# Context rotation, turn of heads and attention of the first gather stage, placed in its second phase behind the search

## The chip, the core and the metric

The kernel runs on one core of one Trainium2 chip. Its engines work side by side, each through its own list of instructions in order: TensorE (PE in the profile; PEld is its weight load), VectorE (DVE), ScalarE (ACT), GpSimd (POOL) and SyncE (SP), and 16 DMA engines that carry the transfers which SP and POOL issue. They meet by semaphores. The metric is the device time of one execution in microseconds (us); lower is better. The kernel before takes 3634.66 us, the median of three runs (3633.17 to 3636.91).

## What is computed

The reference is two blocks of two layers each over 256 tokens of width 1024, all in float32. The change lies in layer 0 of the first block, which handles two streams, the latent tokens and the context tokens, 256 each. Cut to what matters here, for the context:

```python
f, p, q, k, v, gates = split_proj(hc @ w_in[l])
qc, kc = rmsnorm(qc, q_norm[l]), rmsnorm(kc, k_norm[l])          # context: no rotary angles
yac = attend(qc, kc, vc) @ attn_proj[l]                           # softmax attention, 8 heads, 2 key heads
ctx = ctx + m_ctx[2] * merge(yfc, ypc, yac, gates_c, w_out[l])    # sum of three gated branches @ w_out

# peer(h): per token, 8 heads of 16 experts out of 128 * 128
q = (xc @ wq)                                                     # queries
s = einsum(q, sub_keys)                                           # 2 x 128 scores a head
s1, i1 = top_k(s[:, :, 0], 16); s2, i2 = top_k(s[:, :, 1], 16)
top, pos = top_k(s1[:, None] + s2[None, :], 16)                   # 16 picks a head
g = softmax(top)
a = gelu(dot(u_tab[picks], xc))                                   # first table: 128 rows of 1024 a token
out = sum(g * a * v_tab[picks])                                   # second table: 128 rows of 1024 a token
```

## The kernel before, in words

Tokens lie on the 128 partitions, so each stream has two token tiles; tiles 0 and 1 are the latents, 2 and 3 the context. Each token picks 128 experts (`PICKS`). A "row" of the kernel's `RowWork` is one pick for all 128 tokens of a tile: POOL issues an indirect DMA (`issue_row`, L2512) that brings 128 x 1024 numbers into one of ten slots (`ROWS`). A row of the first table (u) is multiplied with the kept token row and summed by one VectorE instruction at L2424. A row of the second table (v) is added to an accumulator in PSUM: VectorE does the upper 512 columns (L2429 for the first, L2432 for the others), TensorE the lower 512 (L2474) by a diagonal matrix that ScalarE writes (L2458). POOL issues a row when VectorE, and for a second-table row also TensorE, has finished with what was in its slot.

The layers have three gather stages. Each handles two token tiles and so has 512 rows in four phases of 128: first table and second table of one tile, then the same of the next. This text counts the rows of the first stage from 0 to 511. It gathers for the latents: rows 0 to 127 are first-table rows and 128 to 255 second-table rows of tile 0, rows 256 to 383 and 384 to 511 the same of tile 1. Tile 1's picks must be written before row 256 can be gathered.

Beside the rows a gather stage hosts "guests", other stages of the program which have nothing to do with the rows. The list that is handed to `experts_stage` (L2537) sets their order, and it is an order written out by hand: each guest stands with a pair of paces, microseconds of its own work per first-table row and per second-table row, and a limit of rows. A guest's VectorE code yields at many places with an amount of work in microseconds; `advance` (L2374) adds it to what is owed and puts so many row instructions there. A small pace means many rows around little guest work. Numbers in the list alone (`begun[0]`, `PICKS`) mean: do rows up to that one. A limit of `2 * PICKS` means that no row from 256 on is done while this guest runs; then the guest goes on without rows between. TensorE and ScalarE put their parts of the rows at the matching places (`run_guest`, L473), TensorE three rows behind (`BEHIND`). At the end of each guest the three engines meet (`meet`, L479): each drains and waits for the other two.

The guests that matter here, in the order of before:
- `topk_stage(0, 1)` (L2265): the search for tile 1. `search_work` (L2144) finds the 16 best by MAX, MAX_INDEX and MATCH_REPLACE; the index work (`places`, L2179, and L2296 and L2302) turns positions into picks; then the softmax of the picks.
- `mix_context_last(0)` (L2668), four stages: `rotate_stage` (L1428, work at L1432 to 1491) norms and gains the context's queries and keys; `turn_heads` (L2597) transposes them on TensorE (L1094) and ScalarE copies them out (L1121); `first_attention` (L2610) runs `pair_attention` (L1493) over eight pairs of heads: scores on TensorE (L1564), negated maximum on VectorE (L1653), exponential on ScalarE (L1682), reciprocal on VectorE (L1618), scaling on ScalarE (L1666), transposes on TensorE (L1580), copy on ScalarE (L1691), values on TensorE (L1598), copy (L1670); `merge_stage(.., "last")` (L1891) multiplies by the gate and branch weights (L1926, L1937) and adds on VectorE (L1976, L1982).
- `to_keys(0, 1)` (L2690), five stages: transposes, the product with `w_out` (L1272), norm, transposes, and `keys_stage` (L2004), which has the first part of the search for the context's first tile within it.
- `topk_stage(0, 2)`: the index work and the softmax of that search.

Weights come in blocks through three ring slots; SP issues the load of the next block at L370 when a slot has been released.

## Time and profile before

| what | value |
|---|---|
| median of three runs | 3634.66 us |
| the profiled execution | 3647.38 us |
| its span in the trace | 3645.6 us |
| TensorE busy | 2707.6 us, 74% |
| VectorE busy | 2481.7 us, 68% |
| ScalarE busy | 809.6 us, 22% |
| GpSimd busy | 1677.4 us, 46% |
| gathers (queue of POOL) | 849.45 MB |
| loads by SP's queue | 235.12 MB |

All times of the trace count from the start of the span. A busy share is an average over stages with different limits, so the stages are read one by one: the first gather stage lies between 451 and 1263 us, and its rows from 128 on begin at 665.3, those from 256 on at 838.6 and those from 384 on at 1080.9. A wait names the engine that waits, the instruction that waits, and what came last before it could start; DVEq, ACTq and PEq are the sequencers of the engines, which show up where engines meet.

### The profile page before, as it was taken

The numbers are of one execution on the slowest core, as the hardware profiler recorded it, in microseconds if no ns is written. First come the engines' busy times: TensorE is split into PE (matmuls) and PEld (weight loads), VectorE is DVE, ScalarE is ACT, GpSimd is POOL, SyncE is SP. The second block draws the span as 40 slices with busy tenths as digits, with TensorE's granted clock in tenths as the row PEclk, the third lists the DMA queues.
The fourth block names the chain that finished last, engine by engine and source line by source line (L and its number), as shares of the span: only waits on it lengthen the run. The fifth ranks groups of instructions, "written<-read, shape, count | busy, mean of one in ns | idle before, by whom it ended". The sixth has DMA issues, their size and how long they took to land. (4 is left out here: it accounts for less than half of the span.)

```text
span 3645.6 us, 31121 instructions
## 1 busy us (share of the span) xinstructions
PE 2707.6 (74%) x8701; PEld 1388.5 (38%) x8701; DVE 2481.7 (68%) x5504; ACT 809.6 (22%) x2039; POOL 1677.4 (46%) x1722
## 2 busy tenths in 40 slices
PE   7988768685787767783087886188608899999998
PEld 3555633123372233221022473032202265566555
DVE  3665877888787687979955558887896536424543
ACT  2242300232113210220033431023003203310341
POOL 1332555675447665776775336667677500000000
PEclk9998879896889978896599888589859999999999
DMA  7444599998999999998999449999999853234322
GB/s 275 173 147 159 191 375 403 382 408 316 363 356 385 388 381 404 409 409 335 410 409 346 171 172 369 407 393 408 407 409 409 350 189 133 100 132 151 134 93 75
DMA packets 353334, 1086.56 MB, mean 298 GB/s; under 512 B 32656, under 2 KB 41356, under 8 KB 352012
## 3 DMA queue, kind: packets, MB, share of 16 engines
q0 software_dynamic: 232592, 849.45, 59.9%
q1 hardware_dynamic: 120572, 235.12, 18.1%
q8 instruction: 73, 1.20, 0.1%
q14 instruction: 97, 0.79, 0.1%
HBM read 1080.21 MB, written 4.24 MB: 297 GB/s over the span
## 5 line engine op out<-in xcount | busy, mean ns | idle before, releaser
L2458 ACT ACTIVATE heads<-common,dots 128x128 f32<-128x128 f32 x768 | 291.3, 399 | 662.6 <-PE psum L2474 504.1
L2424 DVE SCALAR_TENSOR_TENSOR lent<-lent,psum 128x1024 f32<-128x1024 f32 x274 | 326.1, 1218 | 42.2 <-DMA lent<-in_peer_u_dram,picks_u 28.8
L1272 PE MATMUL psum<-ring,turned 128*128 128x512 f32 (+1 forms) x800 | 330.0, 574 | 24.1 <-DVEq L482 6.6
L2514 POOL DMA_INDIRECT lent<-in_peer_u_dram,picks_u x274 | 258.5, 943 | 167.2 <-DVE lent L2424 113.0
L2474 PE MATMUL psum<-proj,heads 128*128 128x512 f32 x374 | 207.9, 648 | 147.2 <-ACT heads L2458 119.6
L2474 PE MATMUL psum<-lent,heads 128*128 128x512 f32 x524 | 285.1, 637 | 39.2 <-DMA lent<-in_peer_v_dram,picks_u 25.0
L2514 POOL DMA_INDIRECT lent<-in_peer_v_dram,picks_u x262 | 253.6, 968 | 102.0 <-issue 44.4
L1926 PE MATMUL psum<-ring,turned 128*128 128x512 f32 x512 | 237.2, 623 | 42.1 <-DVEq L482 17.6
L2432 DVE SCALAR_TENSOR_TENSOR psum<-lent,dots,psum 128x512 f32<-128x512 f32 x262 | 197.8, 755 | 89.2 <-DMA lent<-in_peer_v_dram,picks_u 79.0
L2424 DVE SCALAR_TENSOR_TENSOR proj<-proj,psum 128x1024 f32<-128x1024 f32 x195 | 233.6, 1218 | 30.4 <-DMA proj<-in_peer_u_dram,picks_u 26.8
L2474 PE MATMUL psum<-turned,heads 128*128 128x512 f32 x258 | 143.7, 646 | 147.8 <-ACT heads L2458 129.7
L2514 POOL DMA_INDIRECT proj<-in_peer_u_dram,picks_u x195 | 182.7, 937 | 107.7 <-DVE proj L2424 76.7
L1272 PEld LDWEIGHTS psum<-ring,turned 128*128 128x128 f32 x800 | 156.0, 196 | 194.3 <-issue 173.4
L2514 POOL DMA_INDIRECT proj<-in_peer_v_dram,picks_u x187 | 176.3, 943 | 68.9 <-issue 29.4
L2432 DVE SCALAR_TENSOR_TENSOR psum<-proj,dots,psum 128x512 f32<-128x512 f32 x186 | 140.3, 754 | 69.9 <-DMA proj<-in_peer_v_dram,picks_u 63.4
L884 POOL TENSOR_TENSOR gate_rows<-proj,gate_rows 128x512 f32<-128x512 f32 x60 | 80.7, 1345 | 227.8 <-ACT proj L866 224.4
L2424 DVE SCALAR_TENSOR_TENSOR turned<-turned,psum 128x1024 f32<-128x1024 f32 x135 | 161.8, 1218 | 23.7 <-DMA turned<-in_peer_u_dram,picks_u 18.3
L2474 PE MATMUL psum<-heads 128*128 128x512 f32 x130 | 74.7, 658 | 136.6 <-ACT heads L2458 127.9
L2474 PEld LDWEIGHTS psum<-lent,heads 128*128 128x128 f32 x524 | 82.8, 190 | 239.5 <-DMA lent<-in_peer_v_dram,picks_u 206.8
L2514 POOL DMA_INDIRECT turned<-in_peer_u_dram,picks_u x135 | 129.1, 957 | 95.9 <-DVE turned L2424 54.1
L2474 PEld LDWEIGHTS psum<-proj,heads 128*128 128x128 f32 x374 | 60.3, 193 | 291.0 <-DMA proj<-in_peer_v_dram,picks_u 150.1
L1926 PEld LDWEIGHTS psum<-ring,turned 128*128 128x128 f32 x512 | 101.1, 200 | 175.2 <-issue 147.1
(403 smaller groups left out, 5275.4 us busy)
## 6 DMA issues: line engine op xcount, KB each, us to landing
ring<-in_w_in_dram SPq DMA_DIRECT2D x37, 2048.0 KB, 9.8
proj<-in_ada_w_dram POOLq DMA_DIRECT2D x20, 1024.0 KB, 5.8
heads<-in_ada_w_dram POOLq DMA_DIRECT2D x20, 1024.0 KB, 6.0
ring<-in_peer_wq_dram SPq DMA_DIRECT2D x10, 2048.0 KB, 8.1
lent<-in_w_in_dram SPq DMA_DIRECT2D x9, 2048.0 KB, 8.7
ring<-in_w_out_dram SPq DMA_DIRECT2D x9, 2048.0 KB, 8.6
lent<-in_w_out_dram SPq DMA_DIRECT2D x5, 2048.0 KB, 7.8
ring<-in_w_mk_dram SPq DMA_DIRECT2D x4, 2048.0 KB, 14.3
```

Source lines behind the costliest of these rows:

```text
L884: pool.tensor_tensor(out=acc, in0=self.weights(self.row_pool), in1=acc, op=ALU.add)\
L1272: mm = pe.matmul(psum[:, b % nb, 0:cols], lhs(k, it), w[:, kk, :], start=k == 0, stop=k == k_total - 1)
L1926: mm = pe.matmul(psum[:, 2 * ((q + i) % deep), :], turned_s[place][:, k, i * P:i * P + P], w[:, k, :], start=k == 0, stop=k == KD - 1)
L2424: dve.scalar_tensor_tensor(out=src, in0=src, scalar=1.0, in1=kept_row, op0=ALU.mult, op1=ALU.mult, accum_out=weight).then_inc(rows_used.se ...
L2432: dve.scalar_tensor_tensor(out=acc, in0=part, scalar=weight, in1=acc, op0=ALU.mult, op1=ALU.add)\
L2458: act.activation(diags[n % DIAGS], ident, ACT.Copy, scale=dots[:, j:j + 1]).then_inc(diag_ready.sem, 1)
L2474: pe.matmul(kept_row[:, 0:512], diags[n % DIAGS], row_slot(r)[:, 0:512], start=j == 0, stop=j == PICKS - 1).then_inc(pe_rows.sem, 1)
L2514: pool.indirect_dma_start(out=row_slot(r), out_offset=None, in_=tables_dram[which], in_offset=bass.IndirectOffsetOnAxis(ap=picks_u[:, t, j ...
```

## The change

Of the four stages of `mix_context_last(0)` the first three (rotation, turn of heads, attention) get the limit `2 * PICKS`, so that they stand among the second-table rows 128 to 255, behind the search. The fourth, the last merge, stays with `to_keys(0, 1)` and the limit of the whole stage. The search for tile 1 gets another pace among second-table rows: 0.75 us of its own work per row in place of 0.4. The paces of the other guests, 1.6 and 1.0, are as before.

```diff
-        experts_stage(0, gate_row(0, 0), [begun[0]] + beside([lambda: probabilities(0), lambda: expert_gates(range(2))] + mix_context_first(0), wide) + [PICKS] + search(0, 1)
-                      + beside(mix_context_last(0) + to_keys(0, 1), (1.6, 1.0))
+        experts_stage(0, gate_row(0, 0), [begun[0]] + beside([lambda: probabilities(0), lambda: expert_gates(range(2))] + mix_context_first(0), wide) + [PICKS]
+                      + beside([lambda: topk_stage(0, 1)], (0.4, 0.75), 2 * PICKS)
+                      + beside(mix_context_last(0)[:3], (1.6, 1.0), 2 * PICKS)
+                      + beside(mix_context_last(0)[3:] + to_keys(0, 1), (1.6, 1.0))
                       + beside([lambda: topk_stage(0, 2)], (0.4, 0.6)), follows=1)
```

What the paces do to the order of instructions is told by the lists of each engine. Counted in rows on VectorE's list, the guests stand as follows:

| guest | rows before | rows now |
|---|---|---|
| search for tile 1, with softmax | 128 to 240 | 128 to 188 |
| rotation of tiles 2 and 3 | 245 to 258 | 193 to 208 |
| attention | 260 to 288 | 214 to 256 |
| merge | 298 to 313 | 266 to 281 |
| product with `w_out` | 320 to 333 | 288 to 301 |
| search within the keys' stage | 355 to 386 | 323 to 353 |
| index work and softmax for tile 2 | 386 to 414 | 353 to 391 |

From row 512 on the lists are the same.

VectorE at the middle of attention, before (L2424 are first-table rows; L1653 maxima and L1618 reciprocals of attention):

```order
L1653 TENSOR_REDUCE soft<-psum 128x1
L1618 RECIPROCAL soft<-soft 128x1 x2
L2424 SCALAR_TENSOR_TENSOR lent,dots<-lent,psum 128x1024 x2
L1653 TENSOR_REDUCE soft<-psum 128x1
L2424 SCALAR_TENSOR_TENSOR turned,dots<-turned,psum 128x1024 x2
L1653 TENSOR_REDUCE soft<-psum 128x1
L1618 RECIPROCAL soft<-soft 128x1 x2
```

The end of attention now, with the store of the tile (L2505, L2506) and the next kept row (L2403):

```order
L1653 TENSOR_REDUCE soft<-psum 128x1
L2432 SCALAR_TENSOR_TENSOR psum<-lent,dots,psum 128x512 x3
L1653 TENSOR_REDUCE soft<-psum 128x1
L1618 RECIPROCAL soft<-soft 128x1 x2
L2432 SCALAR_TENSOR_TENSOR psum<-lent,dots,psum 128x512
L2432 SCALAR_TENSOR_TENSOR psum<-turned,dots,psum 128x512 x2
L2505 TENSOR_TENSOR psum<-psum,gate_rows 128x1024
L2506 TENSOR_TENSOR stream<-psum,stream 128x1024
L1653 TENSOR_REDUCE soft<-psum 128x1 x2
L1618 RECIPROCAL soft<-soft 128x1 x2
L488 UNCONDITIONAL_BRANCH
L2403 COPY psum<-mixed 128x1024
```

Between two maxima stand three second-table rows now, where two first-table rows, or one, stood before; the last pair's maxima and reciprocals have none between them.

TensorE at the middle of attention now (L1564 scores, L1580 transposes, L1598 values, L2474 second-table rows; before, no L2474 stood here, since first-table rows have no part on TensorE):

```order
L1564 MATMUL psum<-heads 128x128 x4
L2474 MATMUL psum<-mixed,heads 128x512
L2474 MATMUL psum<-lent,heads 128x512 x2
L1580 MATMUL psum<-common,proj 128x128 x4
L1598 MATMUL psum<-proj 64x128 x4
L2474 MATMUL psum<-lent,heads 128x512 x2
L2474 MATMUL psum<-turned,heads 128x512
L1564 MATMUL psum<-heads 128x128 x4
```

Three rows stand between the scores and the transposes, and three or fewer in front of the next scores.

VectorE at the start of the index work for tile 2 (L2193, L2183 and on), before:

```order
L488 UNCONDITIONAL_BRANCH
L2193 SCALAR_TENSOR_TENSOR heads<-heads,common 128x256
L2432 SCALAR_TENSOR_TENSOR psum<-proj,dots,psum 128x512 x2
L2183 TENSOR_SCALAR heads<-heads 128x128
L2184 TENSOR_SCALAR heads<-heads 128x128
```

and now:

```order
L488 UNCONDITIONAL_BRANCH
L2193 SCALAR_TENSOR_TENSOR heads<-heads,common 128x256
L2424 SCALAR_TENSOR_TENSOR lent,dots<-lent,psum 128x1024
L2424 SCALAR_TENSOR_TENSOR turned,dots<-turned,psum 128x1024 x2
L2183 TENSOR_SCALAR heads<-heads 128x128
```

It has come from among second-table rows to among first-table rows.

## Rows read from the trace of the kernel before

**Rows 1.** the page: the span
```profile
span 3645.6 us, 31121 instructions
```

**Rows 2.** stretches: busy (count) of PE, PEld, DVE, ACT, POOL; clock, DMA, GB/s
```profile
665.30:815.10 149.80, 129.79 (x234) 38.16 (x234) 130.00 (x346) 47.70 (x126) 110.10 (x115) 0.97 1.01 398
815.10:838.60 23.50, 12.92 (x24) 3.27 (x22) 21.45 (x47) 1.60 (x4) 16.15 (x16) 0.86 1.01 399
838.60:896.10 57.50, 29.60 (x170) 20.10 (x170) 45.41 (x99) 22.96 (x76) 29.97 (x32) 0.50 0.85 302
896.10:1080.90 184.80, 148.99 (x550) 98.99 (x550) 148.90 (x379) 27.89 (x66) 89.00 (x95) 0.89 0.98 369
1080.90:1094.10 13.20, 11.31 (x62) 9.81 (x62) 9.51 (x54) 3.22 (x13) 1.26 (x2) 0.74 0.38 122
1094.10:1132.30 38.20, 27.11 (x56) 9.65 (x56) 34.90 (x55) 10.26 (x31) 28.28 (x29) 0.95 1.00 386
1132.30:1263.00 130.70, 108.99 (x196) 30.57 (x196) 78.10 (x104) 38.44 (x98) 90.71 (x97) 0.98 1.01 399
```

**Rows 3.** timeline of VectorE, rows of both kinds (start, us, instruction, idle before)
```profile
847.68 1.21 DVE L2424 SCALAR_TENSOR_TENSOR lent<-lent,psum 128x1024 f32<-128x1024 f32 x1
...
848.82 1.22 DVE L2424 SCALAR_TENSOR_TENSOR lent<-lent,psum 128x1024 f32<-128x1024 f32 x1
...
1127.84 3.33 DVE L2432 SCALAR_TENSOR_TENSOR psum<-lent,dots,psum 128x512 f32<-128x512 f32 x4
```

**Rows 4.** waits of VectorE from 665.3 to 815.1 (us in total, times, longest)
```profile
DVE psum L2432 <- DMA lent<-in_peer_v_dram,picks_u: 3.4, 7, 0.5
...
DVE psum L2432 <- DVEq L482: 0.4, 1, 0.4
```

**Rows 5.** timeline of VectorE, rotation of the third token tile and end of the phase
```profile
815.15 0.82 DVE L1455 TENSOR_TENSOR proj<-proj 128x640 f32<-128x640 f32 x1
...
820.25 0.69 DVE L1464 TENSOR_TENSOR proj<-proj,head_gain 128x512 f32<-128x512 f32 x1
...
837.38 1.22 DVE L2506 TENSOR_TENSOR stream<-psum,stream 128x1024 f32<-128x1024 f32 x1
```

**Rows 6.** groups of VectorE from 838.6 to 896.1 (busy, mean ns, idle before)
```profile
L1653 DVE TENSOR_REDUCE soft<-psum 128x1 f32<-128x256 f32 x16 | 6.7, 420 | 0.1
L2424 DVE SCALAR_TENSOR_TENSOR mixed<-mixed,psum 128x1024 f32<-128x1024 f32 x3 | 3.6, 1217 | 2.0 <-ACTq L482 2.0
...
L1618 DVE RECIPROCAL soft<-soft 128x1 f32<-128x1 f32 x16 | 2.5, 158 | 4.5 <-ACT proj L1682 4.5
```

**Rows 7.** waits of TensorE from 838.6 to 896.1
```profile
PE psum L1580 <- ACT proj L1666: 17.3, 8, 2.7
```

**Rows 8.** timeline of TensorE, second-table rows with a backlog and paced by DMA
```profile
1139.82 3.17 PE L2474 MATMUL psum<-lent,heads 128*128 128x512 f32 x7
...
1156.04 1.12 PE L2474 MATMUL psum<-lent,heads 128*128 128x512 f32 x2 [0.15 <-DMA lent<-in_peer_v_dram,picks_u]
```

**Rows 9.** waits of VectorE from 896.1 to 1080.9
```profile
DVE proj L1976 <- PE psum L1937: 13.4, 2, 8.0
...
DVE heads L2424 <- ACTq L482: 5.1, 1, 5.1
```

**Rows 10.** timeline of TensorE, the first two gate products of the merge
```profile
896.14 15.96 PE L1926 MATMUL psum<-ring,turned 128*128 128x512 f32 x32 [0.60 <-ACTq L482]
...
921.31 14.00 PE L1926 MATMUL psum<-ring,turned 128*128 128x512 f32 x32 [2.34 <-DMA ring<-in_w_in_dram]
```

**Rows 11.** waits of VectorE from 1080.9 to 1132.3
```profile
DVE heads L2193 <- PEq L482: 3.5, 1, 3.5
```

**Rows 12.** timeline of VectorE in the stretch that waits for DMA
```profile
1156.02 0.76 DVE L2432 SCALAR_TENSOR_TENSOR psum<-lent,dots,psum 128x512 f32<-128x512 f32 x1 [0.52 <-DMA lent<-in_peer_v_dram,picks_u]
```

**Rows 13.** timeline of the SyncE queue, loads of the weight blocks that follow
```profile
1063.26 28.43 SPq L370 DMA_DIRECT2D ring<-in_w_in_dram  x2
```

**Rows 14.** the rows that are gathered: issue to landing
```profile
DMA to landing us min/median/max: 4.0/11.7/24.8
```

## The prediction

> **What bounds the kernel now.** I read the page first and took from it only the span, 3645.6 us [rows 1]; the profiled execution took 3647.38 us, 1.8 us more than its span and 12.7 us more than the median of 3634.66 us. The change touches only the first of the three gather stages, so a table by stretches comes next [rows 2]. What a reader is to see there is that no engine is the bound of the whole stage; the DMA column and the VectorE column take turns. I call the 512 gathered rows of the stage by number: rows 0 to 127 are of the first table and rows 128 to 255 of the second, both for tile 0; rows 256 to 383 and 384 to 511 the same for tile 1. The three phases at issue run from 665.3 to 838.6 (173.3 us), to 1080.9 (242.3 us) and to 1263.0 (182.1 us), 597.7 us together.
>
> In the phase of rows 128 to 255 the gathers run at 398 and 399 GB/s [rows 2], and VectorE waits only 11.0 us for all causes in its first 149.8 us (six rows of waits, first and last shown) [rows 4]. Both are nearly full. In the phase of rows 256 to 383 the transfer falls to 302 GB/s while rotation's rest, turn of heads and attention stand in it, and to 369 behind them; at the seam to the last phase it is 122 [rows 2]. From 1132.3 on, VectorE waits 0.52 us before each row of 0.76 us [rows 12], so there a row costs 1.28 us and DMA alone is the bound. The time of the three phases is thus the transfer's time plus what the transfer stands still because VectorE frees the ten row slots too late.
>
> **The price of a row.** Four rows of the second table, one behind the other, take 3.33 us, the last of them 0.76: 0.857 us from start to start [rows 3]. A row of the first table costs 1.14 from start to start, by the starts 847.68 and 848.82 [rows 3].
>
> **Phase of rows 128 to 255, before 173.3 us.** The order lists show what moves. Search with its softmax ended at row 240 and now ends at 188; rotation began at 245 and now at 193; attention stood at 260 to 288 and now at 214 to 256. So nearly all of rotation was in this phase already, and what really enters is turn of heads and attention, while search is packed in half the rows.
>
> A. Search and the rows up to 193. Before, 149.8 us less 11.0 of waits less 117 rows x 0.857 = 100.3 leaves 38.5 us of search. Now 65 rows x 0.857 = 55.7, plus 38.5, plus 0.4 for the meeting of the engines behind it: 94.6 us. DMA would need 65 x 1.28 = 83, so here VectorE becomes the bound.
> B. Rotation, 15 rows: 12.9, and two tiles at 5.8 (815.15 to 820.94) [rows 5] plus 0.3 each for the keys' gain: 25.1 us.
> C. Turn of heads, 3 rows: 2.6, and the wait at its meeting, 2.0 before [rows 6]; TensorE and ScalarE must now finish second-table rows first, so I take 2.9: 5.5 us.
> D. Attention, 45 rows. VectorE's own lower bound: 45 x 0.857 = 38.6, plus 6.7 and 2.5 for the maxima and reciprocals, plus 4.5 of waiting for the exponentials [rows 6]: 52.3 us. TensorE's part in turn of heads and attention was 29.60 us at a granted clock of 0.50, the 1.2 GHz level [rows 2]; at the level of the second-table phases, 0.97, it is about 14.8. Its rows cost 3.17/7 x 2 = 0.9 us with a backlog and 1.12 when paced [rows 8]; with 1.12, 45 x 1.12 + 14.8 = 65.2 us is the upper bound. In the new order list TensorE has three rows between the scores and the transposes of each pair, so its earlier wait for ScalarE, 17.3 us in eight times [rows 7], should be filled by row work. I take 56, nearer the end at which a backlog exists, since VectorE has fallen behind DMA in A and B.
> E. The store of the tile, two instructions of 1.22 [rows 5], 2.5 us; the last pair's reciprocals, which now have no row between them because the limit at row 256 is reached, 1.5; the meeting behind attention, 5.1 as before [rows 9]: 9.1 us.
> Sum 94.6 + 25.1 + 5.5 + 56 + 9.1 = 190.3 us: 17.0 lost. By the ends of D it is 186.6 to 199.5.
>
> **Phase of rows 256 to 383, before 242.3 us.** The 57.5 us with its 32 rows [rows 2] go. The stages from the merge to the key search keep their rows, 32 earlier: what took 184.8 us for 96 rows before stands at rows 256 to 351 with the same waits, among them 13.4 us for TensorE's branch products [rows 9]. The copy of the kept row falls in the first of these waits (8.0 us) and costs nothing; without that cover it would be 1.2. The first gate product took 15.96 us and the second 14.00 [rows 10]; the first began behind a stretch at clock 0.50. TensorE now comes from second-table rows, so I take 2.0 off.
> The Trainium skill, TensorE: Matmul & The Clock Gate, section on the HAM clock gate, says that the array is throttled by default and that activity releases it; the trace agrees as far as 0.50 at 29.60 us busy in 57.5 against 0.97 at 129.79 in 149.8 [rows 2]. Without the rule's help in D, that is with 29.6 instead of 14.8 us, the upper bound there would be 80; without it at the merge the 2.0 us would stay.
> Rows 352 to 383 then get what stood at rows 384 to 414: 32 x 1.14 = 36.5; the rest of the key search, 13.2 less two rows (1.7) less the 3.5 wait = 8.0 us; that 3.5 us meeting [rows 11]; and the last search's index work, 38.2 less 28 rows x 0.857 = 14.2, less 1.5 for the activation weights that belong to rows and less 1.9 that still falls behind row 384 = 10.8. Sum 58.8 us, against 41 for 32 rows by DMA and some 10 for the two weight loads that stood at 1063 to 1092 [rows 13]: VectorE-bound, slots full at the end.
> 184.8 - 2.0 + 58.8 = 241.6: 0.7 gained. I hold it to within 5 us.
>
> **Phase of rows 384 to 511, before 182.1 us.** Nothing but 1.9 us of guest work is left, so the phase is DMA's. It starts with ten rows landed. The eleventh is issued when the first slot comes free (0.9) and lands no sooner than 4.0 us later [rows 14]; 117 more follow at 1.28 [rows 12]: 149.8, in all 154.7, then one row's work and the store, 3.3: 158 us, 24.1 gained. If the full slots bring nothing, it is 128 x 1.28 + 2.5 = 166.3, 15.8 gained; before, two weight loads and a late start stood between full slots and DMA's pace, which now lie in the phase ahead. The other end is 154.
>
> **Sum.** +17.0 - 0.7 - 24.1 = -7.8 us, 3639.6 in terms of the profiled execution and 3626.9 in terms of the median. What is given up in one phase is nearly what is won two phases on; the same instructions run in both kernels but for a few branches. VectorE's share is no argument; how full the slots are at each seam is.
>
> **Rivals.** (1) The credit of the full slots is not cashed, the last phase takes 166.3: +17.0 - 0.7 - 15.8 = +0.5, 3635. For it: before, VectorE stood at row 386 with full slots at 1094.1 and was back at DMA's pace some 50 us later with little to show. Against it: two loads and the index work lay in those 50 us.
> (2) Slower. In attention every row needs ScalarE's diagonal and TensorE's product, and both engines work in order, so the three engines' chain does not overlap with rows. Then D is 65.2 + 17.3 = 82.5 [rows 2, 7, 8], the phase 216.8, and the total +43.5 - 0.7 - 24.1 = +18.7: 3653. It decides from D above 63.8 us, where gain and loss are equal. For it: the 2.3 us waits of each pair are of this chain, and ScalarE's diagonals are new beside it. Against it: the three rows between scores and transposes.
> (3) Better. VectorE alone paces D at 52.3 and the seams go well: +13.3 - 3 - 28 = -17.7, 3617. For it: TensorE's 0.9 us per row with a backlog.
> (4) The clock stays at 1.2 GHz in attention. Rows then cost 1.8 on TensorE and D is 45 x 1.8 + 29.6 = 110.6: the phase 244.9, in all +46.8, 3681. Only the meetings, 2 to 5 us each, speak for it. By the skill's page named above this needs idle time on TensorE, and the meetings alone would have to supply it.
>
> **How the numbers follow.** The forecast holds 0.42, (1) 0.25, (2) 0.15, (3) 0.16, (4) 0.02. The likeliest one's own range, from the bounds of D, of the middle phase and of the last, is 3617 to 3643. For 8 in 10 I reach half way to (2) and past (3): 3613 to 3645. About 0.2%, 7.3 us, is what a measurement of this kernel tells from no change. The forecast lies at that line: half of it counts as faster, nearly half as the same and 0.02 as slower. With (3) that gives faster 0.16 + 0.21 = 0.37, and as the ends of D lean to the lower one I raise it to 0.41; the same is (1) and the rest of the forecast, 0.40; slower is (2), (4) and the forecast's tail, 0.19.
>
> **What the profile after would show.** Right: the phase of rows 128 to 255 at about 190 us and hardly any VectorE wait for DMA in it; attention in 56 us for its 45 rows with TensorE's clock near 1.0; the first gate product of the merge near 14 us; rows 256 to 383 at 242 us; rows 384 to 511 at 158 us, with VectorE waiting for DMA from about row 400 on. Wrong: a wait of VectorE for scores or exponentials above 1 us per pair (rival 2); a last phase of 166 us (rival 1); or a phase of rows 256 to 383 that moved by more than 5 us, which no step here accounts for. The later stages should keep their lengths to a microsecond or two; if they do not, my sum rests on the wrong part of the kernel.

## The result, and the profile of the changed kernel

| | before | changed |
|---|---|---|
| median | 3635.94 us (36 runs, 3629.96 to 3646.32) | 3641.43 us (36 runs, 3629.47 to 3651.3) |
| ratio to before | | 1.0013, 95% interval 1.0007 to 1.0018 |
| profiled execution | 3647.38 us, span 3645.6 | 3638.76 us, span 3636.9 |

The changed kernel is slower by 0.13%, some 4.7 us by the ratio (5.5 between the medians), where 7.8 us less were forecast. The two profiled executions lie the other way round, since one execution scatters by more than that. So the stage is read by marks on VectorE instead: the stage's kept row (L2403), the first MAX of the search (L2136, row 128), the next kept row (L2403, row 256), the first second-table row of tile 1 (L2429, row 384), and the L2403 that follows the stage. Each kernel was profiled twice, the second time as a run of its own (c1 and c2 below).

| us between marks | rows 0-127 | 128-255 | 256-383 | 384-511 | stage |
|---|---|---|---|---|---|
| before | 213.9 | 173.3 | 242.9 | 179.6 | 809.6 |
| before again | 213.7 | 174.2 | 242.2 | 179.8 | 810.0 |
| changed | 213.3 | 193.4 | 240.1 | 166.0 | 812.8 |
| changed again | 213.8 | 192.6 | 236.6 | 166.9 | 809.9 |
| forecast of the change | | 190.3 | 241.6 | 158 | |

Two executions of the changed kernel differ by 2.9 us in the stage, nearly all of it in rows 256 to 383. By the mean of two, the three phases together got 1.8 us longer, against 4.7 us by the ratio of many runs. The other 3 us or so are not located: what lies behind the stage took 2384.5 and 2377.9 us of the span before and 2374.3 and 2384.4 us after, a scatter of up to 10 us in which they can't be seen. (The forecast wanted the later stages to keep their lengths to a microsecond or two; single executions can't show that.)

The stretches of the changed kernel, cut at the steps of the forecast (busy and count of PE, PEld, DVE, ACT, POOL; granted clock, DMA share, GB/s). They answer to [rows 2]:

```profile
663.01:759.70 96.69, 70.92 (x125) 23.49 (x126) 90.76 (x295) 25.82 (x71) 61.45 (x63) 0.89 0.95 347
759.70:784.40 24.70, 18.08 (x37) 6.54 (x35) 22.29 (x50) 4.42 (x11) 15.86 (x18) 0.91 0.96 356
784.40:793.70 9.30, 8.56 (x28) 4.98 (x29) 4.50 (x8) 3.38 (x10) 4.76 (x6) 0.73 0.87 297
793.70:845.40 51.70, 47.89 (x196) 22.81 (x195) 37.11 (x71) 29.76 (x101) 39.02 (x42) 1.00 1.01 398
845.40:856.42 11.02, 6.70 (x44) 3.82 (x42) 3.56 (x8) 3.79 (x13) 3.16 (x4) 0.75 0.93 371
856.42:1050.00 193.58, 155.81 (x608) 105.58 (x608) 158.03 (x427) 30.31 (x76) 90.88 (x97) 0.89 0.98 368
1050.00:1096.57 46.57, 0.00 (x0) 0.00 (x0) 45.92 (x80) 0.30 (x2) 30.39 (x30) 0.50 0.92 322
1096.57:1118.85 22.28, 19.45 (x38) 8.15 (x38) 19.31 (x36) 9.36 (x28) 14.29 (x16) 0.84 0.95 343
1118.85:1262.58 143.73, 122.81 (x219) 32.47 (x218) 84.81 (x112) 40.98 (x103) 103.99 (x111) 1.00 1.03 409
```

The last column is the one that matters. In the last stretch, where nothing but rows is left, the transfer runs at 409 GB/s; that is its pace. Search and rotation now stand among 80 rows and the transfer falls to 347 and 356 GB/s, where before it had 398 [rows 2]. Attention runs at 398 and with TensorE's clock at 1.00 instead of 0.50. And in the 46.6 us before row 384, with the last search's index work in them, VectorE is busy for 45.9 and the transfer gets 322.

A ledger follows from that. For each stretch the time that the transfer stood still, or lost by running slower, is counted as its length x (1 - GB/s / 409). The three phases of before, in the same columns:

```profile
665.33:838.64 173.31, 142.71 (x256) 41.42 (x256) 151.43 (x392) 49.31 (x130) 126.22 (x130) 0.95 1.01 398
838.64:1081.52 242.88, 178.59 (x720) 119.09 (x720) 194.90 (x478) 50.85 (x142) 118.97 (x127) 0.80 0.95 353
1081.52:1261.08 179.56, 147.41 (x314) 50.03 (x314) 120.31 (x208) 51.93 (x141) 120.25 (x126) 0.96 0.96 376
```

and of the changed kernel:

```profile
663.01:856.42 193.41, 152.15 (x426) 61.63 (x426) 158.22 (x426) 67.17 (x206) 124.24 (x130) 0.91 0.96 360
856.42:1096.57 240.15, 155.81 (x608) 105.58 (x608) 203.95 (x506) 30.61 (x78) 121.27 (x127) 0.81 0.97 359
1096.57:1262.58 166.01, 142.26 (x256) 40.62 (x256) 104.12 (x147) 50.34 (x130) 118.29 (x127) 0.98 1.02 400
```

| standing still, us | 128-255 | 256-383 | 384-511 | sum | phases less sum |
|---|---|---|---|---|---|
| before | 4.7 | 33.3 | 14.5 | 52.5 | 543.3 |
| before again | 5.5 | 32.6 | 14.5 | 52.6 | 543.7 |
| changed | 23.2 | 29.4 | 3.7 | 56.3 | 543.3 |
| changed again | 22.6 | 25.5 | 4.1 | 52.2 | 543.9 |

The last column is the bytes moved, divided by 409 GB/s. It is the same in all of them because the same bytes are moved (222.3 MB before, 222.5 now, of which 201 MB are rows and 20.97 MB weight loads), so its agreement is no evidence for anything; the use of the ledger is that it books the rest by phase. By the means of two profiled executions the transfer stands still 17.8 us more in the second phase, 5.5 less in the third, 10.6 less in the fourth. The phases also trade bytes: before, one weight load of 2.10 MB, 5.1 us of transfer, lay in the last phase and 18.88 MB in the third; now all 20.97 MB lie in the third. So 5.1 us of the last phase's gain are a load that went to the phase ahead.

### The profile page after: what moved, and what is told of

Read it like the earlier page. It is cut to its first block and busy times, and to the rows that moved or that the text cites. A ratio compares the mean times of both kernels' runs of the same rounds, so it can differ in the third digit from the quotient of the medians.

```text
span 3636.9 us, 31125 instructions
## 1 busy us (share of the span) xinstructions
PE 2677.1 (74%) x8701; PEld 1379.1 (38%) x8701; DVE 2480.8 (68%) x5504; ACT 805.6 (22%) x2039; POOL 1675.3 (46%) x1722
## 5 line engine op out<-in xcount | busy, mean ns | idle before, releaser
L2424 DVE SCALAR_TENSOR_TENSOR lent<-lent,psum 128x1024 f32<-128x1024 f32 x274 | 325.9, 1219 | 45.7 <-DMA lent<-in_peer_u_dram,picks_u 29.6
L1272 PE MATMUL psum<-ring,turned 128*128 128x512 f32 (+1 forms) x800 | 327.9, 571 | 22.7 <-DVEq L482 6.4
L2514 POOL DMA_INDIRECT lent<-in_peer_u_dram,picks_u x274 | 257.9, 941 | 173.3 <-DVE lent L2424 117.3
L2474 PE MATMUL psum<-proj,heads 128*128 128x512 f32 x374 | 207.9, 650 | 147.3 <-ACT heads L2458 122.5
L2474 PE MATMUL psum<-lent,heads 128*128 128x512 f32 x524 | 284.6, 641 | 41.2 <-DMA lent<-in_peer_v_dram,picks_u 27.3
L2474 PE MATMUL psum<-turned,heads 128*128 128x512 f32 x258 | 143.7, 650 | 198.6 <-ACT heads L2458 182.6
L2424 DVE SCALAR_TENSOR_TENSOR proj<-proj,psum 128x1024 f32<-128x1024 f32 x195 | 233.6, 1219 | 28.7 <-DMA proj<-in_peer_u_dram,picks_u 24.9
L1272 PEld LDWEIGHTS psum<-ring,turned 128*128 128x128 f32 x800 | 154.7, 195 | 192.4 <-issue 172.7
L884 POOL TENSOR_TENSOR gate_rows<-proj,gate_rows 128x512 f32<-128x512 f32 x60 | 80.6, 1343 | 222.8 <-ACT proj L866 219.4
L2474 PE MATMUL psum<-heads 128*128 128x512 f32 x130 | 76.8, 674 | 140.8 <-ACT heads L2458 134.2
L2424 DVE SCALAR_TENSOR_TENSOR turned<-turned,psum 128x1024 f32<-128x1024 f32 x135 | 161.7, 1218 | 21.5 <-DMA turned<-in_peer_u_dram,picks_u 19.2
L2474 PEld LDWEIGHTS psum<-lent,heads 128*128 128x128 f32 x524 | 85.0, 192 | 233.7 <-DMA lent<-in_peer_v_dram,picks_u 192.4
L2474 PEld LDWEIGHTS psum<-proj,heads 128*128 128x128 f32 x374 | 61.5, 194 | 287.3 <-DMA proj<-in_peer_v_dram,picks_u 139.5
```

Source lines behind the costliest of these rows:

```text
L884: pool.tensor_tensor(out=acc, in0=self.weights(self.row_pool), in1=acc, op=ALU.add)\
L1272: mm = pe.matmul(psum[:, b % nb, 0:cols], lhs(k, it), w[:, kk, :], start=k == 0, stop=k == k_total - 1)
L2424: dve.scalar_tensor_tensor(out=src, in0=src, scalar=1.0, in1=kept_row, op0=ALU.mult, op1=ALU.mult, accum_out=weight).then_inc(rows_used.se ...
L2474: pe.matmul(kept_row[:, 0:512], diags[n % DIAGS], row_slot(r)[:, 0:512], start=j == 0, stop=j == PICKS - 1).then_inc(pe_rows.sem, 1)
L2514: pool.indirect_dma_start(out=row_slot(r), out_offset=None, in_=tables_dram[which], in_offset=bass.IndirectOffsetOnAxis(ap=picks_u[:, t, j ...
```

## The experiments

Every edit is against the changed kernel, if nothing else is said. Phase lengths are between the marks, as above; the ratio is against the kernel before, timed on the same chip.

| kernel | 128-255 | 256-383 | 384-511 | stage | median | ratio, 95% interval |
|---|---|---|---|---|---|---|
| e1_no_limit | 186.9 | 247.0 | 166.8 | 814.3 | 3640.04 | 1.0016 (1.0002 to 1.003) |
| e2_pack_only | 180.6 | 243.6 | 182.3 | 819.7 | 3649.82 | 1.0037 (1.0026 to 1.0049) |
| e3_index_late | 192.3 | 228.4 | 168.6 | 803.2 | 3633.77 | 0.9995 (0.9981 to 1.0008) |
| e4_even | 190.8 | 239.3 | 166.1 | 810.0 | 3638.99 | 1.0004 (0.9993 to 1.0015) |
| e5_paces | 204.2 | 219.4 | 168.9 | 806.5 | 3635.17 | 0.9992 (0.9982 to 1.0001) |
| e6_merge_13 | 192.8 | 231.4 | 168.4 | 806.5 | 3635.82 | 0.9993 (0.998 to 1.0007) |
| e7_both | 205.9 | 226.9 | 167.7 | 814.3 | 3642.34 | 1.0009 (1.0 to 1.0019) |
| e8_straddle | 176.1 | 232.0 | 180.4 | 801.8 | 3632.52 | 0.9992 (0.9979 to 1.0004) |
| e8_again | 178.1 | 234.0 | 180.0 | 805.5 | 3632.32 | 0.9984 (0.9975 to 0.9993) |
| e9_straddle_06 | 180.3 | 238.1 | 168.5 | 800.4 | 3631.1 | 0.999 (0.9981 to 0.9999) |

The kernel before, beside them, took 3636.26 us (e1 to e4), 3636.73 (e5 to e8_straddle) and 3637.09 (e8_again, e9). The phase lengths come from one execution each, and in nine of the ten that execution was faster than its kernel's median, by 0.2 us (e1) to 4.8 us (e2), with 3.0 for e3, 2.9 for e8_straddle and 4.5 for e9; only e8_again's lay on its median. The stage lengths of these kernels may therefore be a few us on the short side, and the ratio decides which kernel is faster.

**The two kernels again: how far a stage length can be trusted.**

> The kernel before once more, for the spread of the stage lengths between two profiled executions. If the lengths of the stage's parts are good to 1 us, as the readings assume, it comes to 809.6 us plus or minus 1 with rows 128 to 255 at 173.3, rows 256 to 383 at 242.9 and rows 384 to 511 at 179.6. If they scatter by 3 us or more, the 3.2 us by which the stage of the changed kernel is longer says nothing by itself.

> The changed kernel once more, for the same reason: 812.8 us plus or minus 1 for the stage, 193.4, 240.1 and 166.0 for its last three phases, if stage lengths repeat to 1 us; otherwise the two kernels' stages overlap.

Measured: 810.0 us for before, within 0.4 of its first profile; 809.9 for the changed kernel, 2.9 below its first. The other phases keep to 1 us, the phase of rows 256 to 383 does not (240.1 and 236.6). There all of VectorE's waits came to 39.2 us in the one execution and 34.9 in the other; no single wait explains it, since the one for TensorE's product with `w_out` (L1313 behind L1272) fell from 9.0 to 3.5 and the one for the branch products (L1976 behind L1937) rose from 12.7 to 16.1. Stage differences under 3 us are not read below, and single ones of 3 to 4 us only with the phase in which they arise.

**The pack without attention.** Search is packed as in the change; rotation, turn of heads and attention wait for row 256, so that rotation too stands in the third phase.

```diff
-                      + beside(mix_context_last(0)[:3], (1.6, 1.0), 2 * PICKS)
+                      + [2 * PICKS] + beside(mix_context_last(0)[:3], (1.6, 1.0))
```

> Only the packing of the search (0.75 us of its work per row): rows up to 255 then run with no guest, and rotation, turn of heads and attention stand in the third phase (rotation from row 259). Theory (while VectorE has 1.5 us of work per row the transfer stands, and rows that run without a guest at DMA's pace never give that back): rows 128 to 255 take 96.7 + 63 x 1.28 = 177 to 180 us against 173.3 in the kernel before, the later guests are pushed back by 13 rows, and the total is some 14 us over before, 3650. Rival (slots fill while VectorE is late, and the transfer makes the loss up): 173 us or less for rows 128 to 255, and a total within 5 us of before.

Stretches of this kernel in its phase of rows 128 to 255, cut like the first two of the changed kernel and the rest:

```profile
659.63:756.33 96.70, 71.15 (x125) 23.14 (x126) 90.77 (x294) 25.82 (x71) 61.45 (x63) 0.89 0.95 344
756.33:781.03 24.70, 22.51 (x45) 7.58 (x43) 14.42 (x20) 8.91 (x23) 17.83 (x20) 0.96 0.98 376
781.03:840.27 59.24, 49.51 (x88) 13.10 (x88) 35.70 (x46) 14.78 (x37) 44.74 (x48) 1.00 1.03 409
```

The theory held (180.6 us for 177 to 180, 3649.82 for 3650). The packed search costs the same 96.7 us with the same 344 to 347 GB/s, 15 us of standing still. Behind it nothing is left but rows, at 376 GB/s first and 409 after, and they don't win it back: the phase is 6.4 and 7.3 us longer than in the two profiled executions of before, although rotation has left it. In the ledger it stands still for 17.2 us against 4.7 and 5.5. That is more than its length shows, since it moved 66.8 MB where before moved 69.1, some four rows fewer on their way for the next phase. With rotation in the third phase on top the kernel is the slowest of all. Packing the search is thus a price of some 7 us at least, to be paid before attention brings anything.

**The limit at row 256.**

```diff
-                      + beside(mix_context_last(0)[:3], (1.6, 1.0), 2 * PICKS)
+                      + beside(mix_context_last(0)[:3], (1.6, 1.0))
```

> The changed kernel without the limit at row 256 for rotation, turn of heads and attention; the search keeps its pace of 0.75. The lists then differ from the changed kernel's by one row only: attention ends at row 257. Phases of the changed kernel in its trace: rows 128 to 255 take 193.4 us, 256 to 383 240.2, 384 to 511 166.0. Theory (the pace of the search moves everything, the limit nothing): the three phases within 2 us of these in sum, total within 2 us of the changed kernel, 3641. Rival (the last pair without rows between, and the store that waits for TensorE, is what was underpriced): phase of rows 128 to 255 5 us or more shorter, total 3636.

Measured: 6.5 us less in rows 128 to 255 and 6.9 more in rows 256 to 383 than in the first profile of the changed kernel; ratios of 1.0016 and 1.0013. Without the limit the last pair's second maximum and reciprocals and the 5.1 us meeting stand behind row 256. The limit moves them; a cost or gain of it can't be told.

**Attention spread to the end of the phase.**

```diff
-                      + beside([lambda: topk_stage(0, 1)], (0.4, 0.75), 2 * PICKS)
-                      + beside(mix_context_last(0)[:3], (1.6, 1.0), 2 * PICKS)
+                      + beside([lambda: topk_stage(0, 1)], (0.4, 0.55), 2 * PICKS)
+                      + beside(mix_context_last(0)[:1], (1.6, 1.0), 2 * PICKS)
+                      + beside(mix_context_last(0)[1:3], (1.6, 1.9), 2 * PICKS)
```

> The changed kernel with guest work spread evenly over rows 128 to 255: search at 0.55 us per row (ends at row 210 in place of 188), rotation as it was, turn of heads and attention at 1.9 in place of 1.0 (attention in 24 rows in place of 42, rows 232 to 256). Theory (the packed search keeps the transfer waiting for VectorE in one half and attention lets VectorE wait for the transfer in the other, 10 us of waits in rows 214 to 255): rows 128 to 255 take 184 to 188 us, the rest as in the changed kernel, total 3635. Rival (attention among second-table rows is bound by the chain TensorE, VectorE, ScalarE, and fewer rows between its steps bare it): attention takes more than 45 us for its 24 rows, rows 128 to 255 take 193 us or more, total 3641 or more.

Attention of this kernel (same columns), and VectorE's waits in and behind it (us in total, times, longest):

```profile
811.65:844.40 32.75, 32.69 (x173) 16.79 (x174) 24.54 (x54) 25.24 (x86) 19.77 (x22) 1.00 0.91 324
```

```profile
DVE soft L1653 <- PE psum L1564: 3.3, 4, 0.9
DVE psum L2505 <- PE psum L2474: 2.6, 1, 2.6
```

With 25 rows in this stretch, where the changed kernel has 45 in 54.1 us (791.3 to 845.4), TensorE is busy for all of its 32.75 us at clock 1.00, and VectorE begins to wait for scores. Attention is 21.3 us shorter and what stands ahead of it 18.6 us longer, so the phase comes to 190.8 us, 1.8 and 2.6 below the two profiles of the changed kernel. The theory's 184 to 188 us for the phase were missed, and so were the rival's 45 us and more for attention. With that few rows TensorE is the bound of attention; more rows than the change puts there were not tried.

**The index work of the last search, held back to row 384.**

```diff
-                      + beside([lambda: topk_stage(0, 2)], (0.4, 0.6)), follows=1)
+                      + [3 * PICKS] + beside([lambda: topk_stage(0, 2)], (0.4, 0.6)), follows=1)
```

> The changed kernel with a fence at row 384 ahead of the index work and softmax for tile 2, so that these 11 to 13 us of VectorE's work stand among second-table rows, as in the kernel before, and rows 353 to 383 run without a guest. Theory (a first-table row leaves VectorE 0.14 us of DMA's 1.28, a second-table row 0.42, so work among first-table rows is paid in full): rows 256 to 383 take 240.2 - 48 + 31 x 1.28 = 232 to 234 us and rows 384 to 511 stay at 166 to 168: total 5 to 8 us under the changed kernel, 3635. Rival (slots that are full at row 384 shorten the last phase): rows 384 to 511 grow by the same 6 to 8 us and the total stays at 3641.

The last 46.57 us before row 384 and the first 22.28 behind it, in this kernel:

```profile
1040.13:1086.70 46.57, 0.15 (x2) 0.00 (x0) 45.79 (x122) 0.79 (x3) 28.70 (x32) 0.54 1.02 393
1086.70:1108.98 22.28, 19.57 (x36) 8.27 (x36) 20.35 (x36) 8.31 (x26) 15.73 (x16) 0.80 0.96 350
```

393 GB/s where the changed kernel has 322. Not all of that are rows: 2.26 MB of weight loads fell into this window and 0.69 MB into the other, and the rows alone come to 345 and 307 GB/s. The phase of rows 256 to 383 became 11.7 us shorter (8.2 against the second profile), more than the 6 to 8 expected, and the next 2.6 longer (1.7), so the rival, which had the last phase grow by 6 to 8, is out. The prices of the rows fit that: a second-table row takes VectorE 0.857 us of the transfer's 1.28, which leaves it 0.42 for other work, while a first-table row takes 1.14 and leaves 0.14 [rows 3, 12]. Between first-table rows the work comes in front of the transfer, between second-table rows beside it. In the kernel before it stood behind row 386 already, so this was part of the change, and a loss: 6 to 9 us of it by the stage, 6.5 by the ratios (1.0013 and 0.9995).

**Other paces on top of that.** e5 changes the second phase, e6 the third, e7 both (against e3):

```diff
 e5
-                      + beside([lambda: topk_stage(0, 1)], (0.4, 0.75), 2 * PICKS)
-                      + beside(mix_context_last(0)[:3], (1.6, 1.0), 2 * PICKS)
+                      + beside([lambda: topk_stage(0, 1)], (0.4, 0.65), 2 * PICKS)
+                      + beside(mix_context_last(0)[:1], (1.6, 1.0), 2 * PICKS)
+                      + beside(mix_context_last(0)[1:3], (1.6, 1.3), 2 * PICKS)
 e6
-                      + beside(mix_context_last(0)[3:] + to_keys(0, 1), (1.6, 1.0))
+                      + beside(mix_context_last(0)[3:] + to_keys(0, 1), (1.3, 1.0))
```

> The late-index kernel (index work of the last search held back to row 384; stage 803.2 us, rows 128 to 255 192.3 us), with the search spread over rows 128 to 191 and turn of heads and attention spread from row 221 to row 255, rows being 10 to 15 per cent wider apart in attention. Theory (VectorE's sum of row work and guest work sets the phase, so only the idle seams can be won): rows 128 to 255 shorten by 2 to 4 us, to 188 to 190, the stage comes to 799 to 801, the time 3 us under the late-index kernel. Rival (in attention TensorE is the bound as soon as fewer rows lie between its products): rows 128 to 255 stay at 192 or lengthen, with waits of about 0.9 us of VectorE for TensorE's products at each pair.

> The late-index kernel, with more rows of the first table between the instructions of merge, linear and keys (1.3 for 1.6 of guest work to a row), so that the key search ends about row 377. Theory (the phase of rows 256 to 383 is long because VectorE stands in waits for TensorE's branch products and because rows of the first table are left over behind the work): the rows fall into these waits, rows 256 to 383 take 222 to 225 us in place of 228.4, the stage 797 to 799. Rival (the phase is the sum of VectorE's own work, the waits being elsewhere filled): 227 to 229 and no gain.

> The two edits of the kernels e5 and e6 together on the late-index kernel. Theory: the gains add, rows 128 to 255 at 188 to 190, rows 256 to 383 at 222 to 225, the stage 794 to 797 and the time 6 to 9 us under the late-index kernel, about 3625 us. Rival (what one phase gives the next takes back by a later first transfer): the stage at 800 or above.

All three missed. In e5 the second phase is 12 us longer instead of 3 shorter, and the reason is one row. VectorE's store of the tile, and TensorE's timeline at that place (start, us, instruction, idle before):

```profile
866.58 1.23 DVE L2505 TENSOR_TENSOR psum<-psum,gate_rows 128x1024 f32<-128x1024 f32 x1 [15.54 <-PE psum L2474]
```

```profile
848.91 1.02 PE L2474 MATMUL psum<-turned,heads 128*128 128x512 f32 x2
850.31 14.00 PE L1926 MATMUL psum<-ring,turned 128*128 128x512 f32 x32 [0.37 <-PEq L482]
865.37 1.10 PE L2474 MATMUL psum<-turned,heads 128*128 128x512 f32 x2 [1.07 <-ACT heads L2458]
```

Attention ended at row 255, one row too early. So the merge began in front of the last row, its 14.00 us gate product stands before that row's product in TensorE's list, and the store has to wait for it, for 15.5 us, while all slots are held. Of the 12 us, 9 come back in the next phase (219.4 against 228.4), as the product is then done. e7 has the same wait of 15.5 us, and its third phase is 4.5 us under e6's. In e6 the third phase is 3.0 us longer than e3's, not shorter, which is at the edge of what one execution can tell. That more rows would fill TensorE's waits is not borne out: VectorE's wait for the branch products fell only from 14.4 to 11.9 us, and its waits for first-table rows to land rose from 1.4 to 14.4 us.

**Attention across the border at row 256.** Index work at row 384 as in e3, no limit at row 256, and paces between those of the two kernels:

```diff
-                      + beside([lambda: topk_stage(0, 1)], (0.4, 0.75), 2 * PICKS)
-                      + beside(mix_context_last(0)[:3], (1.6, 1.0), 2 * PICKS)
-                      + beside(mix_context_last(0)[3:] + to_keys(0, 1), (1.6, 1.0))
-                      + beside([lambda: topk_stage(0, 2)], (0.4, 0.6)), follows=1)
+                      + beside([lambda: topk_stage(0, 1)], (0.4, 0.5), 2 * PICKS)
+                      + beside(mix_context_last(0)[:3], (1.6, 1.0))
+                      + beside(mix_context_last(0)[3:] + to_keys(0, 1), (1.45, 1.0))
+                      + [3 * PICKS] + beside([lambda: topk_stage(0, 2)], (0.4, 0.6)), follows=1)
```

> Half way between before and after: the index work of the last search is held back to row 384 as in the late-index kernel, but the search of the second phase is spread to row 211, rotation to 238, and turn of heads and attention stand across the border at row 256 (rows 244 to 276). Theory (the loss in rows 128 to 255 comes from VectorE's sum there, which is above DMA's pace once attention enters; across the border less is lost): rows 128 to 255 at about 181, rows 256 to 383 at about 235, rows 384 to 511 at about 170, the stage at 800, the time 3 us under the late-index kernel. Rival (attention among first-table rows drops TensorE's clock and starves the transfer, as before): rows 256 to 383 at 242 or more and the stage at 807 to 810, no better than before.

> The kernel with attention across the border at row 256 once more, with more timings. Theory (the stage is 8 us shorter than before, by two phases at 176.1 and 232.0 us): 3628 to 3631 us, a ratio of 0.998 to 0.9992 with one as its upper bound or less. Rival (the profiled execution was a lucky one): a ratio of 0.9995 or more and a stage above 806 us.

e9 takes 0.6 for 0.5 and 1.5 for 1.45:

> As e8, with the three stages some 8 to 12 rows earlier: search to about row 203 (0.6 in place of 0.5), attention across the border still but with more of it before row 256, merge and keys at 1.5 in place of 1.45. Theory (every row of attention that lies before row 256 adds to a phase in which VectorE's sum is above the transfer's pace, and gives back less behind it): rows 128 to 255 at 180 to 183, rows 256 to 383 at 228 to 232, the stage 2 to 4 us longer than e8's 801.8. Rival (the place of attention is indifferent between row 244 and 230): within 1 us of 801.8.

The three phases of e9:

```profile
661.25:841.53 180.28, 145.69 (x354) 52.37 (x354) 155.34 (x413) 58.16 (x171) 126.61 (x130) 0.95 0.98 374
841.53:1079.61 238.08, 166.16 (x680) 112.32 (x680) 198.52 (x510) 40.79 (x114) 119.00 (x128) 0.83 0.98 370
1079.61:1248.12 168.51, 139.70 (x256) 41.60 (x256) 112.41 (x158) 49.08 (x130) 121.39 (x127) 0.98 1.01 398
```

Its transfer stands still for 15.4 + 22.7 + 4.5 = 42.6 us, 9.9 less than before, and its stage is 9.2 us shorter; the median of all runs is 6.0 us under before. e8 was profiled twice, 801.8 and 805.5, and is 4.8 us under before in its second timing. Both are faster than before, if by little: e8 by an interval that ends at 0.9993 in its second timing (that of the first, up to 1.0004, holds 1), e9 by one that ends at 0.9999. Both intervals lie wholly under that of the changed kernel, which begins at 1.0007. Between the two nothing can be told: 800.4 lies 1.4 us from e8's better profile, and medians of 3631.1 and 3632.32 us are as near. What e9 pays more in rows 128 to 383 (10.3 us against e8's first profile, 6.3 against its second) it has back in the last phase (11.9 and 11.5 us), since its key search has ended before row 384 and e8's has not. The expected 2 to 4 us loss of e9 did not come.

## Why the forecast was wrong, by its own steps

**Steps A to D were right.** Search to row 193: 94.6 forecast, 96.7 measured, and VectorE busy for 90.8 of it, so it is the bound there as forecast. Rotation 25.1, measured 24.7. Turn of heads 5.5, measured 6.9 (784.4 to 791.3) since VectorE waited 0.8 and 3.6 at the meetings, not 2.9. Attention 56, measured 54.1 (to 845.4). Its waits, in 663 to 856.5:

```profile
DVE psum L2403 <- ACTq L482: 5.1, 1, 5.1
DVE soft L1618 <- ACT proj L1682: 4.5, 9, 0.6
...
DVE psum L2432 <- PEq L482: 3.6, 1, 3.6
...
DVE psum L2505 <- PE psum L2474: 1.7, 1, 1.7
```

The 4.5 us for exponentials are those of before [rows 6], none is above 0.6, and there is no wait for scores: rival 2 is out. TensorE is busy for 47.9 of 51.7 us at clock 1.00: rival 4 is out. By the Trainium skill, TensorE: Matmul & The Clock Gate, section on the HAM clock gate, activity releases the array from its throttle; the trace agrees, with 0.73 in 784.40 to 793.70 and 1.00 behind it. E was 11.0 instead of 9.1: the forecast left out the 1.7 us for TensorE in front of the store. The phase is 193.4 and 192.6 against 190.3: 2.7 us too low.

**The middle phase was right to 5 us, one term in it was wrong.** 240.1 and 236.6 against 241.6. The first gate product was to fall from 15.96 us [rows 10] to 14, as TensorE came from second-table rows:

```profile
856.45 16.32 PE L1926 MATMUL psum<-ring,turned 128*128 128x512 f32 x32 [0.60 <-ACTq L482]
```

It did not, because the 11 us of E lie between. TensorE was idle there from 848.8 to 852.1, waiting for ScalarE's scaling, and its granted clock fell to 0.50 and stayed there until the product was over 4 us old (same columns as the stretches above):

```profile
848.00:850.00 2.00, 0.81 (x11) 0.42 (x8) 1.93 (x4) 0.00 (x0) 1.17 (x2) 1.00 1.03 412
850.00:852.00 2.00, 0.00 (x0) 0.00 (x0) 0.71 (x4) 1.91 (x8) 0.00 (x0) 0.73 1.02 408
852.00:854.00 2.00, 1.90 (x12) 1.33 (x12) 0.00 (x0) 1.35 (x5) 0.00 (x0) 0.50 1.03 412
...
858.45:860.45 2.00, 2.00 (x4) 0.88 (x3) 2.00 (x5) 0.00 (x0) 0.97 (x2) 0.50 0.00 0
860.45:862.45 2.00, 2.00 (x5) 0.85 (x4) 2.00 (x5) 0.00 (x0) 1.70 (x2) 0.83 0.75 231
```

The 0 GB/s in the fourth line is a second thing to read there: no row had been issued since 848.54, all ten slots were full behind the meeting, and the transfer stood still. The sum of rows 352 to 383 was right: the forecast had 36.5 + 10.8 = 47.3 us for these rows and the index work, and from its first instruction (L2193, 1048.65) to row 384 it took 47.9, VectorE-bound.

**The last phase is where the forecast failed.** It said 158 us; measured were 166.0 and 166.9, rival 1's 166.3. By the means of two profiled executions the three phases missed by +2.7, -3.2 and +8.4, so this one makes up the whole 8.0 us of the sum. The step that failed is the start of the phase: it "starts with ten rows landed", the eleventh issued 0.9 us after the start and landed 4.0 us later. POOL's timeline there, from the issue of the fifth row of the phase on, and from the view of issues how long the fifth and the sixth took to land:

```profile
1088.97 0.94 POOL L2514 DMA_INDIRECT heads<-in_peer_v_dram,picks_u  x1 [0.30 <-issue]
1090.21 2.44 POOL L2514 DMA_INDIRECT mixed<-in_peer_v_dram,picks_u  x1 [0.30 <-issue]
1093.38 0.94 POOL L2514 DMA_INDIRECT lent<-in_peer_v_dram,picks_u  x1 [0.73 <-DVE lent L2424]
1094.62 0.93 POOL L2514 DMA_INDIRECT lent<-in_peer_v_dram,picks_u  x1 [0.30 <-DVE lent L2424]
1095.86 0.94 POOL L2514 DMA_INDIRECT lent<-in_peer_v_dram,picks_u  x1 [0.30 <-issue]
1097.10 0.94 POOL L2514 DMA_INDIRECT lent<-in_peer_v_dram,picks_u  x1 [0.31 <-issue]
1099.93 0.97 POOL L2514 DMA_INDIRECT turned<-in_peer_v_dram,picks_u  x1 [1.89 <-PE psum L2474]
1101.55 0.94 POOL L2514 DMA_INDIRECT turned<-in_peer_v_dram,picks_u  x1 [0.65 <-PE psum L2474]
1102.79 0.93 POOL L2514 DMA_INDIRECT proj<-in_peer_v_dram,picks_u  x1 [0.30 <-issue]
...
1109.94 0.94 POOL L2514 DMA_INDIRECT lent<-in_peer_v_dram,picks_u  x1 [1.26 <-DVE psum L2432]
1111.47 0.94 POOL L2514 DMA_INDIRECT lent<-in_peer_v_dram,picks_u  x1 [0.59 <-DVE psum L2432]
```

```profile
heads<-in_peer_v_dram,picks_u POOLq DMA_INDIRECT x1, 6.1
mixed<-in_peer_v_dram,picks_u POOLq DMA_INDIRECT x1, 6.8
```

The ten rows had not landed. At the start of the phase, 1096.57, the first five had; the sixth, issued at 1090.21, landed at 1097.0, three more were on their way, and the tenth was issued only at 1097.10. VectorE freed a slot every 1.5 us there (31 rows in 47.6 us), and at 6 us from issue to landing that keeps, by estimate, four slots in flight all the time. In the second profile it is the same: five had landed. So the transfer still had 123 of the 128 rows to bring: 123 x 1.28 = 157.4 us, and 3.7 of standing still and 4.3 for the last row and the store make 165.4 of the 166.0.

The eleventh row was late as well. The slot of the first second-table row is freed by TensorE, not by VectorE, and TensorE came out of 56.0 us without a product (1041.1 to 1097.1) at clock 0.50. So the eleventh row was issued at 3.4 us, and it landed 4.6 us later, at 8.0 where the forecast had 4.9. From there POOL issues one row every 1.24 us, 0.94 of work and 0.30 between, hardly faster than the transfer's 1.28, and it stopped twice more (1.3 and 0.6 us) for rows of VectorE that stood behind the softmax of the picks, a meeting and the rows' own gate weights. And a row took 5.7 to 6.6 us from issue to landing in this stretch by the medians of the slots, where the forecast used 4.0, the least of all gathered rows [rows 14]. VectorE met the transfer at its twentieth row:

```profile
1118.85 0.76 DVE L2432 SCALAR_TENSOR_TENSOR psum<-lent,dots,psum 128x512 f32<-128x512 f32 x1 [0.67 <-DMA lent<-in_peer_v_dram,picks_u]
...
1258.24 0.76 DVE L2432 SCALAR_TENSOR_TENSOR psum<-lent,dots,psum 128x512 f32<-128x512 f32 x1 [0.52 <-DMA lent<-in_peer_v_dram,picks_u]
1259.49 1.23 DVE L2505 TENSOR_TENSOR psum<-psum,gate_rows 128x1024 f32<-128x1024 f32 x1 [0.49 <-PE psum L2474]
```

That is 22.3 us after the start; by the forecast the twentieth row was to land at 4.9 + 9 x 1.28 = 16.4. So 5.9 us were lost at the seam. The 108 rows from there to the last took 139.4 us, 1.291 each instead of 1.28, 1.2 more. The last row with the store took 4.3 instead of 3.3. Together 8.1. The way of the twentieth row divides the 5.9: it was issued at 16.1 us (1112.71) instead of 12.4, which is 2.5 for TensorE's slot and 1.3 for POOL's stops behind it, and landed 6.1 us later instead of 4.0, which is 2.1. None of these was taken away by itself, so what the phase would gain without one of them stays open.

**The baseline.** The forecast let the last phase of before end at 1263.0. The mark that ends it lies at 1261.08, and its start at 1081.52, so it is 179.6 us and not 182.1. With the middle phase 0.6 the other way, 1.9 us of the 7.8 us gain were a wrong boundary. 17.0 - 0.7 - 24.1 of the forecast stand against +19.3, -4.2 and -13.3 by the means of two profiled executions, +1.8 in all.

**What the forecast did not ask** is the more useful part. It treated the change as one: attention leaves the third phase, the rest follows. The runs take it apart. Packing the search costs some 7 us (e2) and stays lost. Index work that follows into first-table rows costs 6 to 9 us (e3). Both are side effects of moving attention so far. Attention in second-table rows itself is worth more than the sum shows: with the index work back at row 384 the same place of attention has a stage of 803.2 against before's 809.8 (e3, whose median is 0.05% under before, an interval that holds 1), and with a shorter move and a looser search 800.4 (e9). The forecast had the price of the index work about right (10.8 us for it in the middle phase; e3 gives 8.2 to 11.7 back there) but set against it the whole gain of a last phase without guests, and e3's last phase, with the index work back in it, is only 2.6 and 1.7 us longer. So it did not see that the move was avoidable and a loss.

## What to carry to other kernels

When a gather with few slots feeds the engines, count for each phase how long the transfer stands still (length x (1 - rate / full rate)); the stage is its bytes at the full rate plus that, and a move is worth what it does to that sum, not to a busy share. Put other work between those rows that leave the engine the most room, and spread it so that rows plus work never need more than the transfer's pace for longer than the slots can cover. At a seam count the rows that have landed, not the slots: behind a stretch that VectorE paces, with 6 us from issue to landing, five of ten had landed at row 384, and the phase behind took 166.0 and 166.9 us, what its rows take at the transfer's pace with none (166.3). Go through a border of phases row by row; one row on the wrong side of a long product made a phase 12 us longer, of which 9 came back (e5).

## What was not expected of the hardware

TensorE's clock fell within the 11 us of the tail and the meeting behind attention: the mean was 0.75 in 845.40 to 856.42 after 1.00 over 51.7 us, and the product that followed took 16.32 us where the next one took 14.00. In the second profile both were slow, 16.46 and 17.07 us, with the clock at 0.50 at the start of each. In the last 46.6 of the 56.0 us without a product before row 384 it was 0.50, the 1.2 GHz level, and 0.84 in the 22 us behind them.

The gathers reached 409 GB/s, 1.28 us for a row of 128 x 4 KB over 140 us. A row's landing took 4.6 to 6.8 us from its issue around row 384, where VectorE or TensorE freed the slots late, and 9.1 or 9.2 by the medians of the slots in the 140 us behind, where the transfer alone set the pace. The Trainium skill, DMA: Bandwidth & Descriptors, section on the anatomy of one DMA from GpSimd, fits 2.0 us plus the bytes at 436 GB/s, an estimate of 3.2 us for such a row by itself; the trace's least was 4.0 [rows 14], with other rows in flight, and the estimate would have made the forecast still lower.
